# Forgetting heads and first output projection run as one program, the first latent query block ahead of the barrier

## What was changed

- The first layer's heads and the `mix_` projection become one block of programs, `fox_layer`; the barrier between them is gone and the `mix_` loop is written out (72 matmuls per feature block instead of a rolled loop).
- At head 7, step 2, SP waits for the last gate projection and the last jobs, then loads weight tiles 0 and 1 and the gated outputs of heads 0 to 6 into the low half of the normalised input (`act_lo`), which nothing reads any more. Head 7's own output is written by DVE to SBUF (`o_last`), neither stored nor loaded.
- ACT rounds the outputs of heads 0 and 1 after the rounding of head 7's step 6; POOL splits weight tiles 0 and 1 and the low parts of heads 0 and 1 after its last decay; the other heads' parts follow after the last values product on ACT and DVE.
- Latent block 0 (its 72 matmuls) is moved from behind the barrier to the end of `mix_pe`, ahead of the statistics matmuls; the waits of the latents that count finished blocks are lowered by three.
- `turn_probs` takes a range of groups: at step 7 the third group goes behind the last fill projections (first layer: the second gate chunk of the next head; MLA: key chunks 1 and 2 of the next head). MLA key chunks: chunk 0 is due at step 6, chunks 1 and 2 at step 7, and `scores(h+1, 0)` waits for chunk 0 alone.
- In the latents, DVE's `take_raw(2)`, `take_raw(3)`, `take_nope(3, 0)` and head 0's key chunks move ahead of rotary work; POOL's `turn_sin(2)` moves ahead of the low part of the latents.
- `a_w_out` and `b_w_out` are laid out on the host as [partition, block, head, 128], so that a weight tile's load has one run of 4 KB in each partition.

```diff
-def fox_heads(nc, m, dram):
+def fox_layer(nc, m, dram):
+            def prepare_mix():
+                sp.wait_ge(proj_full[proj.bank(last_gate)], proj.nth(last_gate) + 1)
+                sp.wait_ge(job_split, len(jobs))
+                load_w(0)
+                load_w(1)
+                for n in range(2):
+                    sp.wait_ge(out_stored[n], 16 * 2 * (HEADS - 1))
+                sp.wait_ge(small_stored, 16 * (HEADS - 1))
+                for h in range(HEADS - 1):
+                    load_o(h)
...
+                        else:
+                            prepare_mix()
...
-            store_out(HEADS - 1, 3)
...
+            mix_sp()
...
-                for g, blocks in enumerate(prob_groups(i)):
+                for g, blocks in list(enumerate(prob_groups(i)))[groups]:
...
+            def mix_pe():
+                pe.wait_ge(turn_split, split_turns.at[last_turn(8 * HEADS - 1)] + 1)
+                for k in range(HEADS):
+                    pe.wait_ge(*((o_first_split, k + 1) if k < 2 else (o_split, k - 1)))
+                    for fb in range(2):
+                        if k == 0:
+                            pe.wait_ge(w_split, fb + 1)
+                        for c in range(3):
+                            if k == 0 and 3 * fb + c == 5:
+                                pe.wait_ge(out_ready, last_out)
+                            mix_product(fb, k, c)
+                for fb in range(2, KT):
+                    pe.wait_ge(w_split, fb + 1)
+                    pe.wait_ge(y_summed, fb - 1)
...
+                for k in range(KT):
+                    pe.wait_ge(y_split, k + 1)
+                    for c, (col, w) in enumerate(CHUNKS):
+                        three_pass(pe, bank[c][:, 0:w], [(w_hi[0][:, k, :], w_lo[0][:, k, :], m.act_hi[:, k, col:col + w], m.act_lo[:, k, col:col + w])],
+                                   start=k == 0, stop=k == KT - 1)
+                pe.wait_ge(stat_split, 1)
...
                     if i % 2:
-                        turn_probs(h, i)
+                        turn_probs(h, i, TURNS_FIRST)
                     for use in fill[1:] if i == 7 else fill:
                         project(use)
...
+                    elif i == 7:
+                        turn_probs(h, i, TURNS_LAST)
...
+            def round_first_o(k):
+                if k == 0:
+                    act.wait_ge(query_split, HEADS)
...
+                act.wait_ge(o_loaded, 16 * (HEADS - 1))
+                act.activation(o_hi[k][:, :], o_raw[k], ACT.Copy).then_inc(o_first_rounded, 1)
+
+            def mix_act():
+                act.wait_ge(out_ready, last_out)
+                for k in range(2, HEADS):
+                    act.activation(o_hi[k][:, :], o_raw[k], ACT.Copy).then_inc(o_rounded, 1)
...
+            def mix_pool():
+                split_mix(0)
+                split_mix(1)
+                for k in range(2):
+                    pool.wait_ge(o_first_rounded, k + 1)
+                    pool.tensor_tensor(o_lo[k][:, :], o_raw[k], o_hi[k][:, :].bitcast(F32), ALU.subtract).then_inc(o_first_split, 1)
...
+                for n in range(KT - 2):
+                    pool.wait_ge(y_full, 3 * n + 3)
+                    split_mix(n + 2)
+                    add_square(n)
...
-            return w_out[:, bass.ds(fb * P, P)].rearrange("(k p) n -> p k n", p=P)
+            return w_out[:, bass.ds(fb, 1), :, :].rearrange("p a k n -> p (a k) n")
...
+def keys_due(h, i):
+    return {6: [0], 7: [1, 2]}.get(i, []) if h + 1 < HEADS else []
...
-            for n in range(C0 + 1):
+            for n in range(1, C0 + 1):
                 block_products(n)
...
-                    dve.wait_ge(lat_full, 3 * n + c + 1)
+                    dve.wait_ge(lat_full, 3 * n + c - 2)
...
-                pool.wait_ge(lat_full, 3 * (n - 1))
+                if n > 2:
+                    pool.wait_ge(lat_full, 3 * (n - 2))
...
+    for n in ("a_w_out", "b_w_out"):
+        arrays[n] = arrays[n][0].reshape(KT, P, KT, P).transpose(1, 2, 0, 3)
```

278 lines of the change are left out of this document (212 added, 66 removed).

## The program it belongs to

```python
# layer 0
h = rmsnorm(x, a_norm)
q, k, v, f, g = split(h @ a_w_in)                  # 8 heads of 128
logits = q k^T * 128**-0.5 + cumulated log forget  # causal
o = softmax(logits) v
x = x + (o * silu(g)) @ a_w_out                    # the first output projection
# shared by layer 1
ckr = rmsnorm(x, kv_norm) @ w_dkv                  # 256 latent features, 64 rotary
c, kr = rmsnorm(ckr[:256], kv_lat_norm), rope(ckr[256:])
k_nope, v = c @ w_ukv
# layer 1
p = rmsnorm(x, b_norm) @ b_w_in                    # 384 query features, 1024 gate features
q = rmsnorm(p[:384], b_q_norm) @ b_w_uq            # 8 heads of 128 + 64 rotary
x = x + (mla(q, k_nope, kr, v) * silu(p[384:])) @ b_w_out
y = rmsnorm(x, final_norm)
```

## Where the time went without the edit

| | us |
|---|---|
| median of 3 runs | 1448.48 (1446.67 to 1448.85) |
| profiled execution, own time | 1449.67 |
| its span, first to last instruction | 1447.9 |
| PE busy | 1322.6 (91% of the span) |
| DVE, POOL, ACT busy | 702.7, 521.8, 436.6 |
| mean granted PE clock | 0.960 |

### Profiler output for the unedited kernel

One profiled execution on the slowest core, in us unless ns is written; L12 is line 12 of the kernel. 1 busy time (PEld: TensorE's weight loads), 2 busy tenths in 40 slices (PEclk: granted clock), 3 DMA queues, 4 the chain that ended last, 5 costly groups with the idle time before them and its releaser, 6 DMA issues. The chain is left out here.

```text
span 1447.9 us, 21940 instructions
## 1 busy us (share of the span) xinstructions
PE 1322.6 (91%) x8651; PEld 1274.2 (88%) x8651; DVE 702.7 (49%) x1350; ACT 436.6 (30%) x821; POOL 521.8 (36%) x564
## 2 busy tenths in 40 slices
PE   6989999999999999958969996989999999996996
PEld 6989999999999999858969996888989989886996
DVE  5446463446244624634322587356666566663213
ACT  5323232223222322322122322243444344432111
POOL 7434243424352434214663655302222221101541
PEclk9999999999999999989979998989999999997998
DMA  5221212221221120046321157602201222004423
GB/s 197 85 86 52 77 53 81 75 65 57 81 74 61 62 81 31 13 127 211 120 87 62 33 177 228 197 9 65 68 18 54 69 64 59 10 16 140 150 74 134
DMA packets 68398, 123.26 MB, mean 85 GB/s; under 512 B 12576, under 2 KB 43936, under 8 KB 68048
## 3 DMA queue, kind: packets, MB, share of 16 engines
q1 hardware_dynamic: 65872, 113.18, 24.6%
q0 software_dynamic: 2432, 8.78, 2.3%
HBM read 82.24 MB, written 36.95 MB: 82 GB/s over the span
## 5 line engine op out<-in xcount | busy, mean ns | idle before, releaser
L79 PE MATMUL psum<-act,fox_slot_hi 128*128 128x358 f32 (+1 forms) x552 | 184.9, 335 | 11.5 <-DVE act L815 11.4
L80 PE MATMUL psum<-act,fox_slot_hi 128*128 128x358 f32 (+1 forms) x552 | 181.3, 328 | 0.0
L81 PE MATMUL psum<-act,fox_slot_lo 128*128 128x358 f32 (+1 forms) x552 | 180.9, 328 | 0.0
L79 PEld LDWEIGHTS psum<-act,fox_slot_hi 128*128 128x128 f32 x552 | 105.6, 191 | 13.1 <-DVE act L815 13.0
L1101 POOL TENSOR_SCALAR fox_rows<-fox_f_keys,fox_f_query 128x144 f32<-128x144 f32 (+3 forms) x64 | 50.5, 789 | 164.0 <-PE psum L618 163.8
L80 PEld LDWEIGHTS psum<-act,fox_slot_hi 128*128 128x128 f32 x552 | 105.1, 190 | 0.0
L81 PEld LDWEIGHTS psum<-act,fox_slot_lo 128*128 128x128 f32 x552 | 105.0, 190 | 0.0
L720 ACT ACTIVATE fox_rows<-fox_rows,fox_neg_max 128x144 f32<-128x144 f32 (+3 forms) x64 | 50.5, 790 | 103.8 <-DVE fox_neg_max L890 103.0
L79 PE MATMUL psum<-fox_slot_hi,act 128*128 128x256 f32 (+1 forms) x288 | 81.8, 284 | 0.0
L80 PE MATMUL psum<-fox_slot_lo,act 128*128 128x256 f32 (+1 forms) x288 | 81.7, 284 | 0.0
L81 PE MATMUL psum<-fox_slot_hi,act 128*128 128x256 f32 (+1 forms) x288 | 81.6, 283 | 0.0
(11 more groups left out here) (389 smaller groups left out, 4002.5 us busy)
## 6 DMA issues: line engine op xcount, KB each, us to landing
fox_x<-in_xT SPq DMA_DIRECT2D x8, 536.0 KB, 9.7
out<-fox_key SPq DMA_DIRECT2D x8, 536.0 KB, 2.7
mix_o_in<-gated SPq DMA_DIRECT2D x8, 536.0 KB, 4.4
mix_resid<-in_xT SPq DMA_DIRECT2D x8, 536.0 KB, 3.9
resid_b<-mix_resid SPq DMA_DIRECT2D x8, 536.0 KB, 2.7
q_nope<-mla_nope SPq DMA_DIRECT2D x8, 536.0 KB, 6.9
mla_query<-q_nope SPq DMA_DIRECT2D x8, 536.0 KB, 5.9
end_o_in<-gated_b SPq DMA_DIRECT2D x8, 536.0 KB, 4.7
```

The lines of the kernel that those rows point to most:

```text
L79: pe.matmul(out, lh, rh, start=start and k == 0, stop=False)
L80: pe.matmul(out, lh, rl, start=False, stop=False)
L81: last = pe.matmul(out, ll, rh, start=False, stop=stop and k == n - 1)
```

## Measured

The edit saved 3.1% of the run time.

| | before | after | ratio (95%) |
|---|---|---|---|
| first comparison, median us | 1448.66 | 1402.63 (1401.15 to 1408.59) | 0.9692 (0.9662 to 0.9722) |
| second comparison, median us | 1447.23 | 1402.99 (1401.83 to 1405.12) | 0.9697 (0.9684 to 0.9711) |

The change takes 44 to 46 us off; 44.9 were forecast, and 1404 for the time. The profiled execution of the first comparison was the slowest of its four, 1408.59 us with a span of 1406.7; the one of the second comparison took 1402.10, span 1400.3.

A forecast was written before the change was run, and what follows sets the result against it. PE, busy 91%, binds; gains come from its about 125 us of standing or low-clock stretches. 3.0 + 14.6 + 12.2 + 7.3 + 7.0 + 0.8 = 44.9 off 1449.67, less 1.2 for the median: forecast 1404, range 1395 to 1419.

The forecast's parts named there:

- The projection: First layer's output projection: 12.22 us PE gap goes, values' end to projection end 98.5 instead of 115.4 us, gain 16.9.
- The rival in which PE still stands before it: First projection: POOL's low parts late or ACT waits for loads; 1412 us, or 1425 with lead lost; chance 0.08.
- The end of head 7: First layer's last head: added preloads, roundings and splits make the turns end about 2.3 us later; bounds 0 and 4.
- two scalings just beside POOL's splits, the last loses about 1.3, ACT 0.8: End of head 7: POOL's splits slow DVE's last scaling about 1.3 us, ACT's copy about 0.8 late; together 2.3 claimed.
- Block 0: Latent block 0 ahead of the barrier: PE works while POOL splits the second latent tile; gain 12.2, bounds 9 and 13.5.
- the 1.6 us that I added for the low clock: Latent blocks behind the barrier: 1.6 us added to three blocks of 11.8 for the low clock after the gap.
- Latents' order: Latent pairs and head 0's keys: DVE's takes and keys ahead of rotary work; gain 7.3 us, bounds 2 and 11.
- The upper bound of 11: Latents' order: both key waits go whole, and as much again from PE's earlier waits for the pairs' takes.
- the chain on DVE that I had put at 0.6: Head 0's keys: a short DVE chain stays, so only 2.3 of the 2.92 us wait was taken away.
- Changes of head: Seven per layer, waits at third turn (MLA also scores) covered: first layer 3.0 (bounds 1, 5), MLA 7.0 (3, 9).
- Layout: Projection weights' contiguous layout: 0.8 us off the second projection's start, bounds 0 and 1.5.

The follow-up runs named there:

- the experiment: Changed kernel with latent block 0 (72 matmuls) put behind the barrier again, all else kept: 1419.4 us, 0.9793 (0.9764 to 0.9823).

## Looking back

### Why the prediction held, point by point

The places that the prediction named are those that gained, with their waits. That the total met 44 to 46 us so closely is partly luck: several terms were off, and their errors cancelled.

**The projection** is the term that came out closest: a pair without a gap of 23.7 us (627.10 to 650.8; 23.6 forecast), a wait of 2.15 (2.4 to 3.2), six blocks of 72.3 (72.2): 98.2 us where 98.5 were forecast. The rival in which PE still stands before it fell.

**The end of head 7** has the right size from the wrong working. From the turn before the end to the end of values it is 2.7 us longer (2.3 forecast). The step "two scalings just beside POOL's splits, the last loses about 1.3, ACT 0.8" (in sum 2.1, not the 2.3 that was carried on) failed in both parts. It was the first scaling that stood most, 1.72 us instead of 0.69, and the last lost 0.47. POOL began where the working had it, behind its last decay (609.31, with the whole schedule 2.5 us earlier than before); by the working's own times the first low part ran from about 612.9 to 615.3, across the first scaling, and only the last one was priced. DVE's timeline before has that first scaling here:

```profile
614.11 0.69 DVE L900 TENSOR_SCALAR fox_rows<-fox_rows,fox_row_inv 128x912 f32<-128x912 f32 x1
```

ACT's roundings cost nothing beside that; and about 1.0 us came from a thing left out, the values product at clock 0.50 behind the longer waits. The loads were put too late as well (612 to 616, from 334 GB/s; they landed at 608, which is 610.5 in the times of before).

**Block 0.** −12.2 forecast, −13.1 and −11.8 measured in the two profiled executions, some 14 by the experiment. The wait at the barrier is 2.12 us instead of the long one. In the first profiled execution the blocks behind it run at 1.00, so the 1.6 us that I added for the low clock did not come (at 740.70 to 777.30 PE works 36.55 of 36.60); in the second they run at 0.96 and 1.2 of it did. Over the ten profiled executions with block 0 ahead the stage took 78.1 us in six and 79.3 in four.

**Latents' order.** The size holds (7.3 forecast, 7.3 between means that rest on three executions with the old order, 8 to 9 by the times), the mechanism only in part, so that the match is partly luck. I had placed the whole gain at head 0's keys. There the stage brings 2.8 us (56.1 before, mean 53.3 in the ten executions with the new order); the stage of the pairs brings 6.3 (61.5 before, mean 55.2), because `take_raw(2)` no longer stands behind a `turn_add` that waits for a transfer, and nothing where that transfer is early (55.8 in the experiment with the old order). The upper bound of 11 named this place; the working gave it nothing. At the keys the waits of 2.92 and 3.89 became one of 4.0 to 7.7 us: the chain on DVE that I had put at 0.6 is that long. In the profiled execution after, `turn_add` takes 5.96 us beside POOL's subtraction:

```profile
853.16 4.80 POOL L2143 TENSOR_TENSOR mla_c_lo<-mla_latent,mla_c_hi 128x2144 fp32r<-128x2144 f32 x1
```

```profile
853.23 5.96 DVE L2013 TENSOR_TENSOR mla_turned<-mla_turned,mla_raw_sw 128x1072 f32<-128x1072 f32 x1 [0.39 <-POOL mla_raw_sw L2107]
```

**Changes of head.** MLA −7.0 forecast, −6.2 and −7.1 measured. The 0.88 went and 0.5 of it came back before values (0.3 forecast); the 0.39 of "issue" did not go, it became 0.28; what I had not counted, the 0.15 on the keys' low part and 1.5 to 3 us outside the listed waits, made up for it. First layer −3.0 forecast, −4.1 measured: 0.33 is waited for before values where I had 0.55.

**Layout.** 0.8 forecast off the start of the second projection; undoing it moved neither that start (11.59 and 11.53) nor the time, so the term belongs at its lower bound, 0, within what the times can tell.

**Untouched stages** moved by +3 us, which no term could hold: this lies within the scatter told of in the last section, and without it the terms brought 44 to 51.

### What to carry to other kernels

Undo the parts one at a time, and take the largest alone: the pieces added up to the whole, and only so it came out that a sum that was right to the microsecond held terms that, by times, were off by 2 to 7 us and cancelled. When work is put into an idle engine, look at whom its operations hold: POOL's weight splits were not urgent (held back, they cost the projection nothing) and were issued right beside the two DVE operations on which PE waited. A wait at the end of a dependent row is best filled from both sides; with the turn in the middle of the fill instead of at its end, the wait that the change had only moved behind the turn went too.

### What the runs showed of the hardware

- POOL's two-input subtraction holds a one-input DVE operation in SBUF as well: 1.72 us instead of 0.69, ending 0.5 us behind POOL's end (612.85); the second one 1.23 instead of 0.76, 0.56 behind POOL's (616.70). That agrees with the exclusive lock of the Trainium skill ("SBUF — State Buffer", "SBUF: two separate sides"), by which one of the two engines blocks for the other's whole instruction; the prediction had priced it for the last scaling alone, by a row of a two-input operation. DVE's low parts of turned probabilities, which read PSUM, are not held: 1.27 us at 617.18 and 1.16 at 610.01 beside POOL's work, 1.28 and 1.16 before without it.
- Nine loads of 512 and 536 KB in a row moved at up to 423 GB/s, while the first loads of the old projection had moved at 334.
- Stages that no edit touches scatter between profiled executions: the start up to the first heads took 104.9 to 113.1 us, the final norm 21.1 to 23.0, and one transfer in the latents was waited for 0.9 to 8.0 us. The blocks behind the barrier were granted a clock of 1.00 in six executions and about 0.95 in four, which then took 1.2 us longer. Differences of 2 or 3 us between two profiled executions are read by stage or not at all.
